# First conditioning vectors of a two-layer backbone: plain fp32 products in column tiles of 32, and half of the first projection group between their last slabs

### What is the reference?

```python
def modulate(t, gain, shift, scale):
    return rmsnorm(t, gain) * (1 + scale) + shift

silu_c, silu_cc = jax.nn.silu(c), jax.nn.silu(c_ctx)
# layer 0; w_mod[0] is 2048 x 12288
sh_m, sc_m, gt_m, sh_f, sc_f, gt_f = split(silu_c @ w_mod[0] + b_mod[0], 6)
csh_m, csc_m, ... = split(silu_cc @ w_mod[0] + b_mod[0], 6)
ux = modulate(x, g[0], sh_m, sc_m)
uc = modulate(h_ctx, g[0], csh_m, csc_m)
k_c, v_c = split(uc @ w_in[:, FOURIER_WIDTH + Q_WIDTH:], 2)
f_x, q_x, k_x, v_x = split_even(ux @ w_in)
...
x = x + gt_m * rmsnorm(mix_x, g[1])
x = x + gt_f * rmsnorm(sq_relu_mlp(modulate(x, g[2], sh_f, sc_f), mlp_w1[l], mlp_w2[l]), g[3])
```

### What does the change do?

The 64 slabs are no longer split into `whi` and `wlo`. TensorE multiplies `raw` itself as plain fp32 with a stationary tile `crs` of 32 columns, two of them filled; slab k goes to the column tile `32 * (k % 4)`, both halves of the slab in the same tile. So a row has four partial sums on four groups of partitions; they are added when the row is turned, by a product with the selector `sel` in place of the transpose. A buffer of `raw` is loaded again when TensorE has used it. The first four slabs of the first projection group are loaded ahead of the last 16 slabs of `w_mod`, and their products are put behind slabs 54, 56, 58 and 60; the other four follow after the last row. Loads of context, latents and tables change places, and the work of ScalarE and VectorE beside the slabs is written as one sequence. `group_slab` is the body of the loop of `group`, taken out as a function and otherwise as before.

```diff
--- before.py
+++ after.py
@@ -23,17 +23,18 @@
 FG = 4
 D_FF = 4 * D
 SCALE = float(HD) ** -0.5
-EPS_COL, TAB_W = 2048, 2050
+EPS_COL, SEL_COL, TAB_W = 2048, 2050, 2052
 HALF = D // 2
 UNIT = KC
 
 
-W_START = 0
+START_SLABS = 4 * KC
+START_F = 3 * KC
 
 PG_F, PG_Q, PG_KV, PG_WO = 0, 2, 4, 5
 PG_MLP = (9, 57)
 PG_CONV, PG_CO = 41, 53
-W_F, W_KV = 64, 96
+W_F, W_KV = 0, 32
 
 
 def slab_of(pg):
@@ -126,7 +127,8 @@
         cosT, sinT = tab[:, 256:512], tab[:, 512:768]
         masks = (tab[:, 768:896], tab[:, 896:1024])
         dft = tab[:, 1024:2048].rearrange("p (k n) -> p k n", k=2)
-        eps = tab[:, EPS_COL:EPS_COL + 1]
+        eps, sel = tab[:, EPS_COL:EPS_COL + 1], tab[:, SEL_COL:SEL_COL + 2]
+        crs = junk[:, :].rearrange("p (k m) -> p k m", k=KC)
         cT, gT = small[:, 0:32], small[:, 32:160]
         bT, cwT = small[:, 160:352], small[:, 352:400]
         kT = kv[:, 0:1024].rearrange("p (k t) -> p k t", k=KV_HEADS)
@@ -141,7 +143,7 @@
         prob = [yf[:, 512 * i:512 * i + 512] for i in range(2)]
         probT = [ff[:, 2048 + 1024 * i:3072 + 1024 * i].rearrange("p (k q) -> p k q", k=4) for i in range(2)]
         ucs = yf[:, 1024:2048].rearrange("p (k n) -> p k n", k=2)
-        row = (red[0:4, :], acc[0:4, 1, :])
+        row = (red[:, :], acc[:, 1, :])
 
         hf = h[:, :, :].rearrange("p c t -> p (c t)")
         yt = yf.rearrange("p (a d) -> p a d", a=2)
...
@@ -240,7 +242,11 @@
             sp.dma_start(sinkr[:, :], sink).then_inc(small_landed, 16)
             def load_slab(w, s, src):
 
-                if not (isinstance(w, int) and w < SLOTS):
+                if isinstance(w, int) and w < SLOTS:
+                    sp.wait_ge(start_used, START_F - SLOTS + 1 + w)
+                elif isinstance(w, int) and w < SL:
+                    sp.wait_ge(start_used, START_SLABS - SL + 1 + w)
+                else:
                     sp.wait_ge(lo_ready, w - (SLOTS - 1))
                 sp.dma_start(raw[:, s, :].rearrange("p (c n) -> p c n", c=CPS), src).then_inc(w_landed[s], 16)
 
@@ -278,17 +284,23 @@
                         gate_rows(gate_un)
 
 
-            for hv in range(4):
+            for w in range(START_SLABS):
+                hv, k = divmod(w, KC)
                 col0 = (1 - hv // 2) * D + (hv % 2) * HALF
-                for k in range(KC):
-                    w = W_START + hv * KC + k
-                    load_slab(w, w % SLOTS, w_mod[0, k * P:(k + 1) * P, col0:col0 + HALF].rearrange(
-                        "p (c n) -> p c n", c=CPS))
-                    if w == LOAD_X:
-                        sp.dma_start(x[:, :, :], x_in[0].rearrange("(a p) d -> p a d", p=P)).then_inc(x_landed, 16)
-                        sp.dma_start(tab[:, 256:TAB_W], tables[:, 256:TAB_W]).then_inc(tab_landed, 16)
-                    if w == LOAD_CTX:
-                        sp.dma_start(yt, ctx_in[0].rearrange("(a p) d -> p a d", p=P)).then_inc(ctx_landed, 16)
+                if w == START_F:
+                    for s in range(SLOTS):
+                        load_slab(W_F + s, s, group_slabs(att_w_in[0], 0, 0)(s))
+                if START_F <= w < START_F + SLOTS:
+                    sp.wait_ge(lo_ready, w - START_F + 1)
+                elif w >= SLOTS:
+                    sp.wait_ge(start_used, w - SLOTS + 1)
+                sp.dma_start(raw[:, w % SLOTS, :], w_mod[0, k * P:(k + 1) * P, col0:col0 + HALF]
+                             ).then_inc(w_landed[w % SLOTS], 16)
+                if w == LOAD_X:
+                    sp.dma_start(x[:, :, :], x_in[0].rearrange("(a p) d -> p a d", p=P)).then_inc(x_landed, 16)
+                if w == LOAD_CTX:
+                    sp.dma_start(yt, ctx_in[0].rearrange("(a p) d -> p a d", p=P)).then_inc(ctx_landed, 16)
+                    sp.dma_start(tab[:, 256:TAB_W], tables[:, 256:TAB_W]).then_inc(tab_landed, 16)
             wi, wo = att_w_in[0], att_w_out[0]
             mcol = lambda un: UNITS[un][1] * D + UNITS[un][2] * HALF
             def load_rows(j, half):
...
@@ -404,9 +416,11 @@
 
             def turn_rows(hv):
                 pe.wait_ge(row_copied, hv + 1)
+                if hv == 0:
+                    pe.wait_ge(tab_landed, 32)
                 for c in range(8):
-                    last = pe.transpose(ps[:, 5, hv * 32 + 4 * c:hv * 32 + 4 * c + 4],
-                                        row[hv % 2][:, c * P:(c + 1) * P], ident[0:4, 0:4])
+                    last = pe.matmul(ps[:, 5, hv * 16 + 2 * c:hv * 16 + 2 * c + 2], row[hv % 2][:, c * P:(c + 1) * P],
+                                     sel, start=True, stop=True)
                 last.then_inc(row_t, 1)
 
             def beside_slab(w):
@@ -430,23 +444,51 @@
                     turn_rows(w // KC - 1)
 
 
-            pe.wait_ge(crs_lo, 1)
-            for w in range(4 * KC):
+            def group_slab(pg, slot, src, s):
+
+                for half in range(2):
+                    for c in range(CPS):
+                        k = s * CPS + c
+                        for m in (2 * half, 2 * half + 1):
+                            cols = slice(c * GW + m * P, c * GW + (m + 1) * P)
+                            bank = ps[:, 4 * slot + m, :]
+                            pe.matmul(bank, whi[:, s % SLOTS, cols], src[:, k, :], start=(k == 0), stop=False)
+                            last = pe.matmul(bank[:, 0:T], wlo[:, s % SLOTS, cols], src[:, k, 0:T], start=False,
+                                             stop=(k == KC - 1))
+                    if s == SL - 1 and half == 0:
+                        last.then_inc(half_done, 1)
+                last.then_inc(slab_used, 1)
+
+            def first_group_slab(s):
+
+                pe.wait_ge(lo_ready, W_F + s + 1)
+                pe.wait_ge(u_ready, s + 1)
+                group_slab(PG_F, 0, u, s)
+
+            pe.wait_ge(crs_ready, 1)
+            for w in range(START_SLABS):
                 hv, k = divmod(w, KC)
                 beside_slab(w)
                 if k == 0 and hv == 1:
                     pe.wait_ge(small_copied, 1)
                     pe.wait_ge(sink_copied, 1)
-                if k == 0 and hv >= 2:
-                    pe.wait_ge(row_copied, hv - 1)
-                pe.wait_ge(lo_ready, w + 1)
-                for part in (whi, wlo):
-                    for n in range(2):
-                        last = pe.matmul(ps[:, 2 * (hv % 2) + n, :], u[:, k, 0:128],
-                                         part[:, w % SLOTS, n * 512:(n + 1) * 512],
-                                         start=(k == 0 and part is whi), stop=(k == KC - 1 and part is wlo))
-                last.then_inc(slab_used, 1)
+                if k == 0 and hv == 2:
+                    pe.wait_ge(row_copied, 1)
+                if k == 0 and hv == 3:
+                    pe.wait_ge(x_copied, 8)
+                place = w if w < START_F else w + SLOTS
+                pe.wait_ge(w_landed[w % SLOTS], 16 * (place // SLOTS + 1))
+                tile = 32 * (k % 4)
+                for n in range(2):
+                    last = pe.matmul(ps[tile:tile + 32, (0, 2, 0, 6)[hv] + n, :], crs[:, k, :],
+                                     raw[:, w % SLOTS, n * 512:(n + 1) * 512], start=(k < 4), stop=(k >= KC - 4),
+                                     tile_position=(0, tile))
+                last.then_inc(start_used, 1)
+                if w in PE_FIRST:
+                    first_group_slab(PE_FIRST.index(w))
             turn_rows(3)
+            for s in range(SLOTS, SL):
+                first_group_slab(s)
 
             def group(pg, slot, src, slab_waits=None, ahead=None):
 
...
@@ -531,7 +562,6 @@
 
                 return lambda s: pe.wait_ge(u_ready, base + s + 1)
 
-            group(PG_F, 0, u, as_u_comes(0))
             group(PG_F + 1, 1, u)
             pe.wait_ge(sum_done, 2)
             group(PG_Q, 0, u)
@@ -670,7 +700,10 @@
         def _(act):
             def hi(w, s):
 
-                act.wait_ge(w_landed[s], w * 4 + (16 - 4 * s))
+                if isinstance(w, int) and w < SLOTS:
+                    act.wait_ge(w_landed[s], 4 * START_F + 16)
+                else:
+                    act.wait_ge(w_landed[s], w * 4 + (4 * START_SLABS + 16 - 4 * s))
                 if not (isinstance(w, int) and w < SLOTS):
                     act.wait_ge(slab_used, w - (SLOTS - 1))
                 act.activation(whi[:, s, :], raw[:, s, :], ACT.Copy).then_inc(hi_ready, 1)
@@ -697,7 +730,7 @@
             act.activation(sg[:, :], cT, ACT.Exp, scale=-1.0).then_inc(silu_exp, 1)
             act.wait_ge(silu_step, 3)
             act.wait_ge(crs_zero, 1)
-            act.activation(u[:, :, 0:2], cs[:, :].rearrange("p (w k) -> p k w", w=2), ACT.Copy).then_inc(crs_hi, 1)
+            act.activation(crs[:, :, 0:2], cs[:, :].rearrange("p (w k) -> p k w", w=2), ACT.Copy).then_inc(crs_ready, 1)
 
             def square_rows(n, src, total):
 
@@ -707,39 +740,33 @@
```

(163 more changed lines are left out.)

### What does the profiler show before the change?

The page is one execution under the profiler, slowest core; times in us unless marked ns, Lnnn a source line. Parts: engine busy times, 40 slices in busy tenths (PEclk is TensorE's granted clock), DMA queues, the critical chain, the costliest instruction groups (busy, mean ns, idle before and its releaser), DMA issues.

```text
span 2415.1 us, 31021 instructions
## 1 busy us (share of the span) xinstructions
PE 2228.5 (92%) x11247; PEld 1872.0 (78%) x11247; DVE 1820.6 (75%) x1898; ACT 1059.2 (44%) x1278; POOL 185.5 (8%) x56
## 2 busy tenths in 40 slices
PE   6789856878999999999998999997999999999998
PEld 5568734767888888888877888875888888888886
DVE  5778688678878888878888898787887755555565
ACT  6556234334434434434443444443443443443443
POOL 0000121110002012001101011011010100000000
PEclk8989978899999999999999999998999999999999
DMA  8878657666887888888786887785788666656754
GB/s 305 285 238 276 208 190 228 233 235 198 279 297 261 298 287 276 284 296 294 264 296 201 304 282 277 245 276 176 253 279 299 206 190 194 185 192 193 207 190 143
DMA packets 253894, 592.60 MB, mean 245 GB/s; under 512 B 18083, under 2 KB 18611, under 8 KB 253235
## 3 DMA queue, kind: packets, MB, share of 16 engines
q1 hardware_dynamic: 253746, 590.63, 73.5%
HBM read 588.46 MB, written 2.10 MB: 245 GB/s over the span
## 4 chain that ended last, share of the span: by engine, by line
PE 73%; DVE 12%; DMA 6%; issue 4%; ACT 3%; POOL 1%; SPq 0%; DVEq 0%; ACTq 0%; POOLq 0%
PE ps L467 27%; PE ps L468 14%; PE ps L486 10%; PE ps L487 10%; PE ps L488 10%; DVE acc L997 5%; DVE wlo L981 4%; DMA raw<-in_w_mod_dram 2%; ACT whi L676 2%; PE ps L401 1%; DMA mraw<-in_w_mod_dram 1%; POOL red L1578 1%; DMA raw<-in_mlp_w_dram 1%; DMA raw<-in_att_w_out_dram 1%; DMA raw<-in_conv_w_out_dram 1%
## 5 line engine op out<-in xcount | busy, mean ns | idle before, releaser
L981 DVE TENSOR_TENSOR wlo<-raw,whi 128x1024 fp32r<-128x1024 f32 x776 | 1007.7, 1305 | 496.7 <-ACT whi L676 495.5
L676 ACT ACTIVATE whi<-raw 128x1024 fp32r<-128x1024 f32 x776 | 816.9, 1058 | 1013.3 <-PE ps L468 372.5
L467 PE MATMUL ps<-u,whi 128*128 128x512 f32 x3072 | 1082.8, 398 | 8.2 <-DVE wlo L981 6.1
L468 PE MATMUL ps<-u,wlo 128*128 128x256 f32 x3072 | 862.1, 281 | 0.0
L467 PEld LDWEIGHTS ps<-u,whi 128*128 128x128 f32 x3072 | 579.0, 188 | 147.4 <-DVE wlo L981 7.0
L468 PEld LDWEIGHTS ps<-u,wlo 128*128 128x128 f32 x3072 | 583.0, 190 | 0.2
L486 PE MATMUL ps<-whi,h 128*128 128x512 f32 x1152 | 453.1, 393 | 16.0 <-DVE wlo L981 16.0
L487 PE MATMUL ps<-wlo,h 128*128 128x512 f32 x1152 | 452.6, 393 | 0.0
L488 PE MATMUL ps<-whi,h 128*128 128x512 f32 x1152 | 452.1, 392 | 0.0
L997 DVE SCALAR_TENSOR_TENSOR acc<-mraw,cs,acc 128x1024 f32<-128x1024 f32 x278 | 368.0, 1324 | 18.7 <-DMA mraw<-in_w_mod_dram 18.5
L486 PEld LDWEIGHTS ps<-whi,h 128*128 128x128 f32 x1152 | 218.5, 190 | 63.9 <-DVE wlo L981 18.3
(11 more groups left out here) (151 smaller groups left out, 1272.4 us busy)
## 6 DMA issues: line engine op xcount, KB each, us to landing
raw<-in_mlp_w_dram SPq DMA_DIRECT2D x512, 512.0 KB, 4.6
mraw<-in_w_mod_dram SPq DMA_DIRECT2D x278, 512.0 KB, 4.9
raw<-in_w_mod_dram SPq DMA_DIRECT2D x106, 512.0 KB, 4.7
raw<-in_conv_w_in_dram SPq DMA_DIRECT2D x96, 512.0 KB, 5.2
raw<-in_att_w_in_dram SPq DMA_DIRECT2D x40, 512.0 KB, 4.8
raw<-in_att_w_out_dram SPq DMA_DIRECT2D x32, 512.0 KB, 6.0
raw<-in_conv_w_out_dram SPq DMA_DIRECT2D x32, 512.0 KB, 6.0
tab<-in_b_mod_dram SPq DMA_DIRECT2D x8, 512.0 KB, 6.1
```

Of the source, the lines that this page charges most:

```text
L467: pe.matmul(bank, whi[:, s % SLOTS, cols], src[:, k, :], start=(k == 0), stop=False)
L468: last = pe.matmul(bank[:, 0:T], wlo[:, s % SLOTS, cols], src[:, k, 0:T], start=False, stop=(k == KC - 1))
L676: act.activation(whi[:, s, :], raw[:, s, :], ACT.Copy).then_inc(hi_ready, 1)
L981: dve.tensor_tensor(wlo[:, s, :], raw[:, s, :], whi[:, s, :], ALU.subtract).then_inc(lo_ready, 1)
```

### What were the times without the change?

| what | value |
|---|---|
| median of 3 runs | 2416.33 us (2412.91 to 2417.96) |
| the profiled execution, time / span | 2416.94 us / 2415.1 us |
| TensorE matmul busy | 2228.5 us (92%) |
| VectorE busy | 1820.6 us (75%) |
| ScalarE busy | 1059.2 us (44%) |
| memory read over the span | 588.46 MB, 245 GB/s |
| mean granted TensorE clock | 0.962 of full speed |

### What did the forecast say?

The prediction took transfers, not TensorE, to set the pace until the first projection group. It summed -6 (slabs), -11 (tail) and +5 (gap and lower clock) to -12 us, giving 2404 us, range 2392 to 2420 us.

### Did it help?

Change in run time: +0.61%.

The changed kernel took 2434.08 us (median of 5 runs, 2431.94 to 2440.31), the kernel before 2417.96 us beside it; the ratio is 1.0061 with a 95% interval of 1.0037 to 1.0085. It is about 16 us slower, where 12 us faster had been forecast. The profiled execution took 2435.32 us, with a span of 2433.5 us.

A forecast was written before the change was run, and what follows sets the result against it.

The forecast's parts named there:

- The price of a slab: On TensorE, a slab's two plain fp32 products of 512 columns should take 1.78 us at full clock.
- its overlap: Over the slab loop, neighbouring column tiles overlap; four buffers give 1.72 us a slab, some 6 us less over 60 slabs.
- paced by transfers up to 147.89 us: Before the first projection group, transfers and not TensorE set the pace: a buffer round of 9.09 us, 1.82 us a slab.
- Moving half of the group: Four of the first projection group's eight slabs move ahead of the last row: 11.2 us off its tail, partly filling waits.
- The gap and the lower clock: Before the last 16 slabs load: 2 us of gap beyond the projection slabs' transfers, about 3 us at lower clock behind it.
- the terms of the moved half group: Around the last row: 11 us gained off the tail, 5 us given back for gap and lower clock.
- The way to the other side: Column tiles do not overlap, TensorE is serial, with a cold clock on top: 2421 us; 0.17 was the chance of slower overall.
- Its terms for TensorE: In the serial case: 64 slabs at 1.78 us, turns 14 us, four inserted slabs 11 us.

### Why was the prediction wrong?

**The main cause.** The change made the kernel slower because a slab's two plain fp32 products stand in one column tile and 16 of the 64 slabs stand between token turns that use the whole array. There a slab takes 1.83 us and the turn 1.09 us, one behind the other, 2.92 us a pair; before, the four fast products of a slab took 0.93 us and the turn 0.89 us. TensorE, not memory, then sets the pace (it is busy for 23.92 of 24.00 us at the turns of the context tokens): the second row of vectors came at 92.23 us instead of 81.86. With the halves put into two column tiles and nothing else changed, slab and turn took 2.07 us, the second row came at 81.92 us, and the kernel took 2417.06 us beside 2435.83. With the halves left in one tile and the turns placed two at a time, so that two slabs could overlap, the second row came at 80.01 us, and the kernel took 2426.22 us, 5.4 us above the kernel before beside it where the change itself was 16.1 us above. The second, smaller cause is the half group between the last slabs: put back behind them, it gave 9.6 us.

**The price of a slab was right, its overlap was not.** The prediction took 1.78 us for a slab's two products from the plain fp32 turn, and 1.83 us was measured. It then had neighbouring column tiles overlap, so that transfers would pace all 64 slabs at 1.72 us, 6 us less over 60 slabs. This step failed: it left out that a turn stands behind each of 16 slabs, and there a slab and its turn took 2.92 us. The prediction's own prices, 1.78 us for the slab and 0.89 us for the turn, already make 2.67 us. It also read the kernel before as paced by transfers up to 147.89 us, but from 44.08 to 52.27 us the chain of waits of that kernel holds TensorE alone (start, length, L401 the turn, L445 the slab):

```profile
44.08 0.89 PE ps L401 x8
44.97 0.93 PE ps L445 x4
45.90 0.89 PE ps L401 x8
46.79 0.93 PE ps L445 x4
```

A pair took 1.82 us there, so TensorE had no time to spare beside these turns before the change. In the stretch with no token turn, between the second and the third row, the change did gain: 26.3 us for 16 slabs instead of 29.4. By the third row the balance was 7.2 us lost.

The TensorEngine Tiling (Array Packing) page of the Trainium skill states, under Key Properties, that a change of tiling mode, and not just of the tile, drains the engine (lets it run empty). The trace agrees: with the turns between, a slab starts 1.09 us behind the turn and the next turn 1.83 us behind the slab, while two slabs side by side take 1.85 us together. It does not tell a drain from a turn that simply needs every column. The switch itself looks small: with the turns two at a time, two of them took 1.98 us (37.18 to 39.16), so the second took 0.89 us where one between slabs takes 1.09. By these two lengths a switch costs about 0.2 us, an estimate, and most of the loss is the missing neighbour.

**Moving half of the group was to take 11.2 us off the tail and partly to fill waits ahead of it. It took 5.4 us off and filled none.** This is the second step that failed. From the copy of the fourth row to the end of the group the time fell from 27.0 to 21.6 us only: the first product behind the row came 7.4 us after the copy (164.82 to 172.26), where it had come 2.1 us after it (145.83 to 147.89). Before, the first four pairs of tokens were ready and could start at once; now the row that has just been copied must be turned and its tokens shifted first, and the chain then goes on through the rounding (1.05) and subtraction (1.24) of the next slab of the group. Between the third and the fourth row the time rose from 34.6 to 46.3 us. The kernel with the half group put back behind the 64 slabs shows what the move did there: that kernel needs 29.4 us between these rows and 27.7 us behind them, so the move added 17.0 us and took off 6.1. TensorE was busy for 36.5 of the 46.3 us against 25.1 of the 29.4: 11.3 us more, about what the moved products take (4 x 2.8 us). Its idle time did not fall but rose, from 4.2 to 9.9 us. The prediction's sum had taken these products off the tail and set nothing against it where they went.

**The gap and the lower clock were undersized, by less.** The prediction had 2 us for the gap beyond the transfers and 3 us for the lower clock. TensorE stood idle for 7.15 us behind the third row, in a chain of copy (1.02), rounding (0.95), subtraction (1.24) and transfer (3.73), 3.4 us of it beyond the transfer. Behind the gap one slab took 3.59 us and the turn of the row 3.50 us instead of 1.83 and 1.95, 3.3 us in these two pieces alone. With the half group put back behind the slabs, the kernel took 2426.20 us beside 2435.83: the sum of the terms of the moved half group was a loss of 9.6 us, not a gain of 6.

**The way to the other side that the prediction named** was a TensorE with no overlap anywhere, and 2421 us. Its mechanism was half of what happened: no overlap in the 16 slabs beside turns, overlap in the others. The price it gave was too low: it left out the gap and the late start behind the fourth row. Its terms for TensorE (114, 14 and 11 us) make 139 us, and it does not say how 2421 us follows from them.

**What the change is worth without the two costs.** With the halves apart and the half group behind the slabs, the kernel took 2412.04 us, a ratio to the kernel before of 0.9969 (0.9953 to 0.9985). That is 7.7 us by the medians (2419.69 against 2412.04) for what is left of the change when neither cost stands against it; how much of that is the plain products and how much the changed order of loads was not tried. The two costs overlap in part, 18.8 and 9.6 us alone but 23.8 together. The changed kernel's further 4.8 us behind the first group are not explained; the same part differs by 3.8 us between two profiles of that kernel.

### What carries over to other kernels?

Price a product in a narrow column tile by what stands before and behind it in TensorE's order: alone between full-width products it costs its whole length (here 1.83 us a slab), and it is cheap only in a row of neighbours in other tiles (here 1.85 us for two). Spread the products of one buffer over different tiles, so that the overlap does not hang on the next buffer having landed. Work moved between two stages gains only if the engine was waiting there; check as well what the shorter tail will wait for first.

### What did the runs show of the hardware?

Plain fp32 products of 32 stationary columns and 512 moving ones overlapped almost fully across column tiles: one slab in one tile took 1.83 us, two slabs in two tiles 1.85 us, three in three tiles 1.86 us, and two slabs spread over four tiles 1.06 us (a length in the timeline, which gives 1.92 us for two slabs in two tiles). The page TensorE: Matmul & The Clock Gate of the Trainium skill gives, in Part 3 under the measured speedups, 2.38 times for three column tiles; here three slabs in 1.86 us are 2.95 times the rate of one (3 x 1.83 / 1.86), and the measurement decides for this kernel.

After an idle time of 7.15 us TensorE ran at its lower level, with a granted clock of 0.50 from 125.59 to 132.69 us: a slab of 1.83 us took 3.59 us. With the halves in two tiles a slab took 1.92 us at the same granted clock of 0.50, behind 8.13 us of idle time, instead of 1.05 us, so the spread over tiles also halves what the lower clock costs a slab (0.87 us instead of 1.76).
